# Copying the sample's window states two batches at a time: one kernel, one changed loop

## What was changed

The loop over passes 8 to 11 issues one copy of two batches for group 1 and one for group 0, both when the first quarter of vT is projected. The copies of the second batch at `k_ready`, and the wait for it, are gone. The rows copied are the same. The count that SP waits for at the end goes from 32 copies to 24.

```diff
-COPIES = 4 * DB
+COPIES = 2 * DB + 2 * (DB // 2)
...
                 with pool.Fori(0, DB // 2) as i:
                     pool.wait_ge(vT_ready, (i + DB) * 4 + 1)
-                    move(1, i * 2, 1, slice(0, kept[1]))
-                    move(0, i * 2, 1, slice(0, kept[0]))
-                    pool.wait_ge(k_ready, (i + DB) * 4 + 1)
-                    move(1, i * 2 + 1, 1, slice(0, kept[1]))
-                    move(0, i * 2 + 1, 1, slice(0, kept[0]))
+                    move(1, i * 2, 2, slice(0, kept[1]))
+                    move(0, i * 2, 2, slice(0, kept[0]))
```

## The computation

```python
kv_all = jnp.concatenate([buf, jnp.stack([ka[:, :, g], va[:, :, g]], axis=2)], axis=1)
...
win_new.append(kv_all[:, T:])
```

## Where the time went without the edit

| | before |
|---|---|
| median of three runs | 3714.6 us (3707.55 to 3717.62) |
| the profiled execution | 3717.6 us |
| its span | 3716.1 us |
| TensorE (PE) busy | 3355.2 us, 90% |
| VectorE (DVE) busy | 1316.7 us, 35% |
| ScalarE (ACT) busy | 956.8 us, 26% |
| GpSimd (POOL) busy | 420.6 us, 11% |
| mean granted clock of TensorE | 0.936 |
| dilated attention, passes 0 to 12 | about 194 to 1456 us of the span |

### Its profile

How to read it: one execution, slowest core, us unless ns; L and a number is a source line. 1 busy time by engine, 2 the same in 40 slices (tenths; PEclk the granted TensorE clock), 3 DMA queues, 4 the chain that set the end, 5 groups by cost and what they waited for, 6 DMA issues and landing times. The chain is left out here.

```text
span 3716.1 us, 51101 instructions
## 1 busy us (share of the span) xinstructions
PE 3355.2 (90%) x18808; PEld 2786.7 (75%) x18808; DVE 1316.7 (35%) x3549; ACT 956.8 (26%) x1862; POOL 420.6 (11%) x565
## 2 busy tenths in 40 slices
PE   3989999999999997999999988999999994259799
PEld 2868888888888886999999975666666663149787
DVE  5203222222232222222111115555656664853333
ACT  4412222222222222212222213333333431010121
POOL 0000000000000000000000003332232230013200
PEclk6989999999999996999999997999999997579899
DMA  3143333323223332322222223333222334656343
GB/s 117 29 154 124 117 119 124 109 93 125 78 85 108 111 105 72 98 79 84 84 86 84 83 72 114 112 112 113 88 81 72 109 111 144 225 179 215 128 136 116
DMA packets 349642, 408.38 MB, mean 110 GB/s; under 512 B 112041, under 2 KB 305290, under 8 KB 347370
## 3 DMA queue, kind: packets, MB, share of 16 engines
q1 hardware_dynamic: 308186, 182.18, 17.6%
q0 software_dynamic: 41232, 223.21, 17.3%
HBM read 318.14 MB, written 175.19 MB: 133 GB/s over the span
## 5 line engine op out<-in xcount | busy, mean ns | idle before, releaser
L109 PE MATMUL dil_PJ<-all_xT_hi,dil_w_hi 128*128 128x512 f32 x1152 | 469.5, 408 | 17.4 <-DVE dil_w_lo L634 17.4
L111 PE MATMUL dil_PJ<-all_xT_hi,dil_w_lo 128*128 128x512 f32 x1152 | 454.7, 395 | 0.0
L110 PE MATMUL dil_PJ<-all_xT_lo,dil_w_hi 128*128 128x512 f32 x1152 | 454.5, 395 | 0.0
L109 PE MATMUL gate_ps<-all_xT_hi,gate_w_hi 128*128 128x416 f32 x960 | 346.0, 360 | 13.4 <-DVE gate_w_lo L1082 13.4
L111 PE MATMUL gate_ps<-all_xT_hi,gate_w_lo 128*128 128x416 f32 x960 | 337.6, 352 | 0.0
L110 PE MATMUL gate_ps<-all_xT_lo,gate_w_hi 128*128 128x416 f32 x960 | 337.0, 351 | 0.0
L2176 PE MATMUL mla_S<-mla_k,mla_q 96*128 96x512 f32 (+3 forms) x640 | 293.2, 577 | 12.9 <-ACT mla_p L1964 7.5
L109 PEld LDWEIGHTS dil_PJ<-all_xT_hi,dil_w_hi 128*128 128x128 f32 x1152 | 216.9, 188 | 98.7 <-issue 36.2
L2204 PE MATMUL mla_O<-mla_v,mla_pT 128*128 128x66 f32 x2176 | 272.7, 275 | 4.6 <-DVE mla_rec L2123 4.6
L2204 PEld LDWEIGHTS mla_O<-mla_v,mla_pT 128*128 128x128 f32 x2176 | 264.9, 196 | 9.0 <-issue 7.2
L111 PEld LDWEIGHTS dil_PJ<-all_xT_hi,dil_w_lo 128*128 128x128 f32 x1152 | 216.6, 188 | 50.0
(11 more groups left out here) (268 smaller groups left out, 5514.2 us busy)
## 6 DMA issues: line engine op xcount, KB each, us to landing
out_win_sample<-in_state_win POOLq DMA_DIRECT2D x16, 4088.0 KB, 14.8
mla_kv<-in_state_win POOLq DMA_DIRECT2D x72, 512.0 KB, 12.2
scr_gates<-gate_out POOLq DMA_DIRECT2D x120, 208.0 KB, 2.2
mla_qb<-scr_hs POOLq DMA_DIRECT2D x32, 768.0 KB, 12.0
dil_raw<-in_w_in SPq DMA_DIRECT2D x36, 512.0 KB, 4.2
proj_gm<-scr_gates SPq DMA_DIRECT2D x40, 416.0 KB, 3.3
gate_ckv<-in_cache_ckv SPq DMA_DIRECT2D x256, 64.0 KB, 1.8
out_win_sample<-in_state_win POOLq DMA_DIRECT2D x8, 2032.0 KB, 8.4
```

Source lines behind the costliest of these rows:

```text
L109: pe.matmul(out, w[0], x[0], start=first, stop=False)
L110: pe.matmul(out, w[0], x[1], start=False, stop=False)
L111: return pe.matmul(out, w[1], x[0], start=False, stop=last)
```

## Expected

TensorE was taken to bound the kernel; stalls plus clock, 3 x (48.2 + 2.0) = 150.6 us and 42.7 us in pass 8, add 193 us to 3717.6, 3911 us, or 3908 us as median; range 3868 to 3995 us.

## Timing with the edit

The edit cost 4.8% of the run time.

| | before | after |
|---|---|---|
| median | 3711.07 us (four runs, 3706.70 to 3717.62) | 3892.92 us (four runs, 3885.83 to 3896.21) |
| the profiled execution | 3717.62 us | 3888.76 us |
| its span | 3716.1 us | 3887.2 us |
| mean granted clock of TensorE | 0.936 | 0.919 |

The ratio is 1.0485, with a 95% interval of 1.0461 to 1.0511. Two DMAs fewer in each of four passes have made the kernel 182 us slower.

A forecast was written before the change was run, and what follows sets the result against it.

The forecast's parts named there:

- TensorE-bound, and issue work, moment and semaphore at nothing: Passes 8 to 11: TensorE is full; fewer POOL issues, one burst at vT's first quarter and fewer semaphore counts give nothing.
- The split follows the outermost dimension, on POOL's queue too: POOL's merged copies: a transfer gets no more engines than outermost entries, so each new copy runs on two.
- The pace of an engine: Group 1's copy on two engines: 32 x (2.55 + 0.03) = 82.6 us, ending 83.8 us after POOL's issue.
- My upper end: Copies on separate pairs at 2.89 us a run: 44 us more, 3952 us.
- One SP packet for each run: On the two busy engines, one SP packet passes per 65 KB run: 32 of 82 during the burst, 50 afterwards.
- my lower bound: Three SP packets pass for each run, each stall 10 us shorter: 3868 us.
- Who waits: DVE's unit 4 masking waits for unit 0's record store, then ACT, then TensorE: 48.2 us in passes 9 to 11.
- The clock: TensorE restarts at a granted clock of 0.50 after each stall: 2.0 us added a stall.
- The second copy on another pair: Group 0's copy runs on other engines than group 1's, 20 us, over long before; separate pairs had chance 0.78.
- The rival of 3989 us: Both copies on one pair of engines: 20 us more per stall, +81 us; chance 0.09.
- the two others at 3715 us: Copies spread over all 16 engines (chance 0.07), or narrow but harmless because SP's transfers get past (0.05).
- A sign that couldn't be read: Changed profile: 4,064 KB copies land after 80 to 95 us, 992 KB ones after some 22.

The follow-up runs named there:

- four_at_once: Changed kernel with four one-batch copies a pass in the old shapes, all at vT's first quarter: 3709.37 us, 1.0007 of the kernel before.
- pair_wide: Changed kernel with its two-batch copies cut into 32 (group 1) and 16 (group 0) pieces put outermost: 3706.34 us, 0.9999 of the kernel before.
- eight_batches: Changed kernel with one copy of all eight batches for each group, in pass 8 alone, batch outermost: 3757.94 us, ratio 1.0127.
- runs_16k: Changed kernel with its merged copies cut into runs of 16,384 bytes, batch still outermost: 3834.40 us, ratio 1.0328.

## Looking back

### Why the prediction was right, point by point, and what was off

It named slower by 193 us with the sum at 3908 us; measured were 181.8 us and 3892.92 us. Of the 15 us between, 3.5 are the kernel before itself, whose median was 3711.07 us this time against the 3714.6 us that I had started from.

- **TensorE-bound, and issue work, moment and semaphore at nothing.** Held: four_at_once and pair_wide measure these parts alone at 1.0007 and 0.9999.
- **The split follows the outermost dimension, on POOL's queue too.** Held for 2, 4 and 8, where I had it from SP's copies with an 8 only the earlier trace rows. The Trainium skill's rule (DMA: Bandwidth & Descriptors, section "Why a DMA increments its semaphore by 16 and not by 1"), by which the engines are the largest number up to 16 that divides that dimension, agrees in all three runs; with pair_wide at 16 and 32 the merged form is as fast as the old one.
- **The pace of an engine: the term that was mis-sized.** I took 2.55 + 0.03 us a run from the stores of y. Measured are 2.40 us a run and 2.43 from one to the next, so the burst ends at t0 + 80.2 instead of t0 + 83.8. The stores of y come in runs of 4,096 B from SBUF, with other traffic beside them; which of these made the figure too high no run tells. Two terms of the sum stood there without a row: 1.2 us before the first run, for which 1.4 was measured, and 0.7 us for the completion, which no row shows by itself. With it, what was left after the burst took 2.0 us, to t0 + 82.1, where I had 2.2. The stalls are shorter for the pace above all: predicted 3 x 48.2 + 40.7 = 185.3 us, measured 171.9, 13.4 less, which is more than the 11.5 us that the sum of the prediction was over. My upper end, 2.89 us a run as in a full burst, was the wrong side.
- **One SP packet for each run.** Held: in eight_batches 16 and 16, in runs_16k 32 and 32 and 52 and 52, and the 82 packets that stand ahead of the first records were enough to keep them until the burst's end in all four passes. Two counts beside it were off, without harm: with the completions 86 packets and not 82 have to pass, and as SP's load is issued 10 us after the burst begins, (80.2 - 10) / 2.43, some 29 of them and not 32, have their turn during it. Three for each run, my lower bound, is excluded: the records would have got through during the burst.
- **Who waits.** Held to the instruction: the mask of unit 4 on DVE, ACT's exponentials, TensorE's transposes. TensorE stops at t0 + 40.4 (predicted 40.3), and from the masking to the transposes are 2.5 us, as I had it. Pass 8 is 37.3 us where I had 40.7, smaller than the others for the reason given.
- **The clock.** I had 2.0 us a stall; the stage's end gives 1.8 on average with all else that is not a stall, pass 10 alone 1.2 (lengthened by 45.5 us with a stall of 44.3).
- **The second copy on another pair.** Held, with luck in it: the prediction said that no row spoke for or against it. The 22.6% of 16 engines just after the issue show that it ran on other engines, and the stalls have the length of 32 runs and not of 40; 8 more runs would have been 20 us more a stall. The rival of 3989 us falls by this, and the two others at 3715 us by the result.
- **A sign that couldn't be read.** I had written that the 4,064 KB copies would land after 80 to 95 us and the 992 KB ones after some 22. The view shows the reverse, from 1,000 to 1,620 us of the changed kernel:

```profile
out_win_sample<-in_state_win POOLq DMA_DIRECT2D x4, 4064.0 KB, 2.3
...
out_win_sample<-in_state_win POOLq DMA_DIRECT2D x4, 992.0 KB, 80.3
```

Both copies count on one semaphore, and a landing is told by its counts of 16. I read it so: with two engines of sixteen at work for each copy, the counts of the engines that carry nothing come at once and are put to the first copy, and the last counts of all, those of the long burst, to the second. By the letter of my text, "if the copies land within 20 us, the step on the split is wrong", a reader would have dropped a step that is right. The landings of two transfers on one semaphore can't be told apart here; the 80.3 us are the end of the pair, and the share of the engines, 12.0%, is the row that tells the split. The sign beside it could be read: the weight load issued at t0 + 10 lands after up to 72.5 us and a record store after up to 66.5.

### What to carry to other kernels

Before several copies are merged into one, look at the order of the dimensions in the shape that the instruction carries: a count of 2, 4 or 8 in front takes the copy from sixteen engines to that many, and it is cheap to put a count of 16 or more in front instead. A DMA that nobody waits for is still not free: with runs of 65 KB on few engines it let one packet of SP's queue through per run, and every transfer that was spread over all engines then waited for those few. To price such a thing, count the packets that stand ahead of the first awaited transfer on a busy engine, completions with them, multiply by the time of a run, at most up to the burst's end, and look for the first instruction that reads or reuses what is late; the stall of pass 8 was 37, 37 and 45 us for two, four and eight engines, since each had the same 32 runs.

### What the runs showed of the hardware that I had not expected

- **SP's issuing itself is held up.** The issues of record stores in pass 10, before (1237 to 1312 us) and after (1325 to 1400 us), with the shortest, median and longest time of one in ns:

```profile
L483 SPq DMA_DIRECT2D scr_oa<-dil_rec x16: 332/432/1060, 1243.8 to 1305.3; - x16
...
L483 SPq DMA_DIRECT2D scr_oa<-dil_rec x6: 431/11132/19314, 1331.4 to 1392.9; - x6
```

Three issues in a row (at 1334.40, 1353.76 and 1373.11 us) take 19.31 us each, which is 8 x 2.41, and a store has 8 rows for each engine. I read from this that SP could put a further row in only when the two busy engines had taken one out; in pass 9 a single issue takes 37.2 us, 15 runs, which this reading doesn't explain. The records of unit 0, for which DVE waits, were fully issued by 1353.7 us, so this comes on top of the mechanism and does not set the stall. The 61.97 us of the six stores in the timeline are issuing throughout; of the 17.20 us of the earlier trace rows most was waiting between the units.
- **Narrow copies on POOL's queue write small packets.** The 2,048 packets more on q0 are 512 a pass, although the runs are fewer (80 instead of 96). The DMA view of the 5 us after POOL's issue in pass 10 of the changed kernel has them:

```profile
DMA packets 589, 0.26 MB, mean 53 GB/s; under 512 B 576, under 2 KB 585, under 8 KB 585
```

Most come in the second microsecond after the issue (502 packets of q0 between 1316 and 1317 us). A price of theirs shows nowhere: nothing of the stage's 179.9 us is left for it but the 1.8 us a stall. pair_wide's copies don't have them: 128 packets of q0 in its first burst, its 64 + 32 runs and 32 completions. What they are for no run tells.
- **The run length sets the price, not the occupation.** With two engines held until 80 to 93 us after the issue in all three, the kernel is 0.28% slower at 4 KB a run, 3.28% at 16 KB and 4.85% at 65 KB.
